# A fused hybrid attention layer on 8 cores: three changes in the order of its setup

## The diff under test

Three things are moved; what is computed is the same. (1) The identity, the far biases (`cfar`) and the flags are loaded after the third slice of w_ada and are waited for with the later constants; silu waits for `cT` and `bcol` alone, and VectorE casts its weight pieces first. (2) ScalarE issues the store of each key tile right behind its copy, in place of SyncE. (3) The casts of the sample's first two chunks leave the setup's weight loop and are issued by GpSimd at the start of the main block (chunks 2 and 3 follow there as before); the transpose of chunk 0 is planned behind tile 0's projections and the transpose of tile 1, in front of its own modulation.

```diff
@@ -278,7 +279,6 @@
             do('cs', c=2 * T + 2)
             do('cs', c=2 * T + 3)
         if T == 0:
-            stream_x(0)
             prep_window_keys(0)
             prep_window_queries(0)
             for qb in range(4):
@@ -287,6 +287,8 @@
             tile_x(1)
         else:
             do('si', T=T)
+        if T == 0:
+            stream_x(0)
         if T < 8:
             do('md', slot=1, j=1, n=512)
             part = stream(2 * T)
@@ -626,7 +628,7 @@
             s_ms = sem("ms")
             s_mu = sem("mu")
             s_kv = sem("kv")
-            n_ca, n_cb = 5, 6
+            n_ca, n_cb = 2, 9
 
             banks = [psA[:, i * 512:(i + 1) * 512] for i in range(4)] + [psB[:, i * 512:(i + 1) * 512] for i in range(3)] + [psC[:, 0:512]]
 
@@ -682,15 +684,15 @@
 
                 lda(cT, cT_d.ap())
                 lda(bcol, bcol_d.ap())
-                lda(identf, ident_d.ap())
-                lda(cfar, dap(relfar_d, 0, [[0, 128], [1, 8]]))
-                lda(flags, dap(flags_d, 0, [[0, 128], [1, 66]]))
                 for dc in range(8):
                     if dc >= 3:
                         e.wait_ge(s_mu, dc - 2)
                     e.dma_start(out=WA[dc % 3][:], in_=wada_d.ap()[dc * 128:(dc + 1) * 128, :]).then_inc(s_wa[dc % 3], 16)
                     weights(dc)
                     if dc == 2:
+                        ldb(identf, ident_d.ap())
+                        ldb(cfar, dap(relfar_d, 0, [[0, 128], [1, 8]]))
+                        ldb(flags, dap(flags_d, 0, [[0, 128], [1, 66]]))
                         ldb(BWf, bw_d.ap())
                         ldb(BDf, bd_d.ap())
                         ldb(maskw, maskw_d.ap())
@@ -709,12 +711,6 @@
                     e.dma_start(out=dap(gate_d, j * 1024, [[1, 128], [128, 8]]), in_=gcol[:, j * 8:(j + 1) * 8],
                                 allow_slow_non_contiguous=True).then_inc(s_gs, 16)
                 for g in range(8):
-                    for h in range(4):
-                        k = g * 4 + h
-                        e.wait_ge(s_ek, k + 1)
-                        r0 = (h * NP[0] + g // 2) * 128
-                        e.dma_start(out=kd_d[0].ap()[r0:r0 + 128, (g % 2) * 512:(g % 2) * 512 + 512],
-                                    in_=KS[k % NKS][:]).then_inc(s_st[k % NKS], 16)
                     for b in range(4):
                         k = g * 4 + b
                         e.wait_ge(s_ev1, k + 1)
@@ -747,6 +743,10 @@
                         if k >= NKS:
                             e.wait_ge(s_st[k % NKS], 16 * (k // NKS))
                         e.copy(out=KS[k % NKS][:], in_=banks[h]).then_inc(s_ek, 1)
+                        e.wait_ge(s_ek, k + 1)
+                        r0 = (h * NP[0] + g // 2) * 128
+                        e.dma_start(out=kd_d[0].ap()[r0:r0 + 128, (g % 2) * 512:(g % 2) * 512 + 512],
+                                    in_=KS[k % NKS][:]).then_inc(s_st[k % NKS], 16)
                     else:
                         e.mul(out=QT[0][:, h * 512:(h + 1) * 512], in_=banks[h], mul=0.125).then_inc(s_ek, 1)
 
@@ -772,8 +772,6 @@
                         e.wait_ge(s_wc['pool'], f - 7)
                         src, dst, n, eng, nth = piece(f + 3)
                         e.dma_start(out=FB[f % NFB][:, 0:n], in_=src).then_inc(s_f2[f % NFB], 16)
-                    if f in (20, 30):
-                        cast_x(1, (f - 20) // 10)
 
             def setup_pe(e):
                 e.wait_ge(s_silu, 1)
@@ -809,14 +807,13 @@
                         ins.then_inc(s_kv, 1)
 
             def setup_dve(e):
-                e.wait_ge(s_ca, 16 * n_ca)
+                for f in (0, 2, 4, 6):
+                    cast1(e, f)
+                e.wait_ge(s_cb, 16 * n_cb)
                 e.tensor_copy(out=identb[:], in_=identf[:])
                 e.tensor_tensor(out=cdiff[:], in0=cfar[:, 0:4], in1=cfar[:, 4:8], op=ALU.subtract).then_inc(s_self, 1)
                 e.tensor_scalar(out=negLR[:], in0=flags[:, 0:2], scalar1=-1.0, scalar2=BIG,
                                 op0=ALU.add, op1=ALU.mult).then_inc(s_self, 1)
-                for f in (0, 2, 4, 6):
-                    cast1(e, f)
-                e.wait_ge(s_cb, 16 * n_cb)
                 e.tensor_tensor(out=lamp[:, 0:64], in0=lamv[:, 0:64], in1=lamv[:, 64:128], op=ALU.mult)
                 e.tensor_tensor(out=lamp[:, 64:128], in0=lamv[:, 128:192], in1=lamv[:, 192:256],
                                 op=ALU.mult).then_inc(s_self, 1)
@@ -850,6 +847,7 @@
                                 in0=dap(BWf, 0, [[8 * 384, 128], [384, 8], [1, 128]]),
                                 scalar1=negLR[:, 1:2], scalar2=None, op0=ALU.add)
                 e.wait_ge(s_mu, 8)
+                e.wait_ge(s_ca, 16 * n_ca)
                 for b in range(2):
                     e.tensor_tensor(out=shf[:, b * 8:(b + 1) * 8], in0=psC[:, b:16:2], in1=bcol[:, 0:8], op=ALU.add)
                     e.scalar_tensor_tensor(out=s1p[:, b * 8:(b + 1) * 8], in0=psC[:, 16 + b:32:2], scalar=1.0,
@@ -1041,6 +1039,9 @@
         def pool_main(e):
             q = Queue(e)
             e.memset(VAW[:], 1.0).then_inc(s_ones, 1)
+            for c in range(2):
+                e.dma_start(out=xb_d[1].ap()[c * 512:(c + 1) * 512, :],
+                            in_=x_d[1].ap()[c * 512:(c + 1) * 512, :]).then_inc(s_cs[8 + c], 16)
             for n, a in enumerate(plan):
                 k = a['k']
                 if k == 'cs':
```

## The computation

```python
def hybrid_layer(x, c, w_in, w_out, w_ada, b_ada, ...):
    mod = jax.nn.silu(c) @ w_ada + b_ada
    shift, scale, gate = jnp.split(mod, 3, axis=-1)
    u = x * (1.0 + scale[:, None]) + shift[:, None]
    proj = u @ w_in
    qa, ka, va, ga, qb, kb, vb, gb = jnp.split(proj, SPLIT_OFFSETS, axis=-1)
    oa = window_gqa(qa, ka, va, sink, rel_bias) * jax.nn.silu(ga)
    ob = diff_attention(qb, kb, vb, lq1, lk1, lq2, lk2, subln_w, rel_bias, lambda_init) * jax.nn.silu(gb)
    h = jnp.concatenate([oa, ob], axis=-1) @ w_out
    return layer_norm(ALPHA * x + gate[:, None] * h, ln_g, ln_b)
...
y_prompt = hybrid_layer(x_prompt)   # 8 x 4096 x 1024
y_sample = hybrid_layer(x_sample)   # 2 x 8192 x 1024
```

## Baseline

| what (slowest core, core 6) | us |
|---|---|
| time of the profiled execution / span of its slowest core | 3858.26 / 3856.7 |
| spans of the eight cores | 3793.2 to 3856.7 |
| SyncE issues the fourth slice of w_ada | 98.49 |
| TensorE's wait before the modulation's matmuls, and their busy time | 88.0, 82.1 |
| VectorE starts to modulate the first group of x | 171.16 |
| last values of the setup copied | 449.05 |
| ScalarE's key copies waiting for earlier key stores to land, in total | 204.8 |
| first loads of keys and values in the main block issued | 457.72 |
| first attention product of the main block | 480.20 |
| SyncE issues the transpose of the prompt's second tile | 536.41 |
| first matmul for the sample's keys | 548.39 |

### Profiler output for the unedited kernel

The page is one execution under the profiler, slowest core; times in us unless marked ns, Lnnn a source line. Parts: engine busy times, 40 slices in busy tenths (PEclk is TensorE's granted clock), DMA queues, the critical chain, the costliest instruction groups (busy, mean ns, idle before and its releaser), DMA issues.

```text
span 3856.7 us, 73905 instructions; the slowest of 8 cores (3793.2 to 3856.7 us)
## 1 busy us (share of the span) xinstructions
PE 3050.2 (79%) x28440; PEld 1763.5 (46%) x28440; DVE 1102.7 (29%) x2593; ACT 2440.2 (63%) x2525; POOL 150.7 (4%) x224
## 2 busy tenths in 40 slices
PE   0924788688888888788888888888888888888875
PEld 0811344344444444444444444455545555555553
DVE  0201123243532434324333343231032113202213
ACT  0000165566657666576665766677987897799885
POOL 0122000000000000000000000000000000000000
PEclk9966899899999999999999999999999999999999
DMA  9999922933324324243142331221231222122211
GB/s 139 239 90 121 121 73 54 95 87 74 113 53 105 97 64 115 60 100 105 47 124 66 78 107 47 80 75 51 74 96 51 70 74 81 45 63 86 67 59 57
DMA packets 330455, 328.17 MB, mean 85 GB/s; under 512 B 236416, under 2 KB 240896, under 8 KB 328192
## 3 DMA queue, kind: packets, MB, share of 16 engines
q1 hardware_dynamic: 319408, 269.29, 30.1%
q0 software_dynamic: 10704, 54.14, 8.7%
HBM read 246.61 MB, written 76.23 MB: 84 GB/s over the span
## 4 chain that ended last, share of the span: by engine, by line
PE 41%; ACT 20%; issue 14%; DVE 11%; DMA 1%; another core or an unknown queue 1%; ACTq 1%; DVEq 0%; SPq 0%
ACT sb_PT L1224 19%; PE ps_psB L1154 13%; PE ps_psA L1089 7%; PE ps_psC L1180 7%; PE ps_psC L1185 7%; PE ps_psC L1195 3%; PE ps_psA L1097 2%; DVE sb_xg L1267 1%; PE ps_psA L1119 1%; DVE sb_FB L1354 1%; PE ps_psC L1142 1%; DVE sb_OBf L1389 1%; DVE sb_OBr L1334 1%; DVE sb_OBr L1409 1%; PE ps_psA L1111 1%
## 5 line engine op out<-in xcount | busy, mean ns | idle before, releaser
L1224 ACT ACTIVATE sb_PT<-ps_psA,sb_cfar 128x1024 bf16<-128x1024 f32 x1280 | 1343.5, 1111 | 668.6 <-PE ps_psA L1089 502.8
L1154 PE MATMUL ps_psB<-sb_VA,sb_PT 128*128 128x129 bf16 x16384 | 1250.4, 224 | 15.6 <-issue 11.1
L1154 PEld LDWEIGHTS ps_psB<-sb_VA,sb_PT 128*128 128x128 bf16 x16384 | 1030.5, 99 | 407.3 <-issue 264.0
L1089 PE MATMUL ps_psA<-sb_QT,sb_KT 64*128 64x512 bf16 x4096 | 747.5, 390 | 285.2 <-ACT sb_PT L1224 261.7
L1224 ACT ACTIVATE sb_PT<-ps_psA,sb_farS 128x1024 bf16<-128x1024 f32 x768 | 799.9, 1110 | 88.6 <-PE ps_psA L1089 84.2
L1089 PEld LDWEIGHTS ps_psA<-sb_QT,sb_KT 64*128 64x128 bf16 x4096 | 193.6, 93 | 730.9 <-issue 679.9
L1180 PE MATMUL ps_psC<-sb_xg,sb_W 128*128 128x512 bf16 x1352 | 396.8, 395 | 71.1 <-DVE sb_xg L1267 67.9
L1185 PE MATMUL ps_psC<-sb_W,sb_xg 128*128 128x512 bf16 x1280 | 364.4, 393 | 59.7 <-DVE sb_VS L1284 43.4
L1195 PE MATMUL ps_psC<-sb_WO,sb_OT 128*128 128x512 bf16 x768 | 221.9, 381 | 37.5 <-DVE sb_OBr L1334 26.6
L1409 DVE COPY sb_OBr<-ps_psB 128x780 f32<-128x780 f32 x48 | 46.3, 965 | 526.7 <-PE ps_psB L1154 526.7
L749 ACT CAST sb_KS<-ps_psA 128x512 bf16<-128x512 f32 x32 | 18.6, 585 | 273.8 <-DMA kd<-sb_KS 204.8
(11 more groups left out here) (104 smaller groups left out, 1831.0 us busy)
## 6 DMA issues: line engine op xcount, KB each, us to landing
sb_VA<-vd SPq DMA_DIRECT2D x256, 260.0 KB, 3.2
sb_KT<-kd SPq DMA_DIRECT2D x256, 256.0 KB, 2.7
xsb<-xs POOLq DMA_DIRECT2D x16, 1024.0 KB, 18.0
sb_FB<-xp SPq DMA_DIRECT2D x32, 512.0 KB, 5.1
yp<-sb_FB SPq DMA_DIRECT2D x32, 512.0 KB, 2.9
sb_WA<-w_ada SPq DMA_DIRECT2D x8, 1536.0 KB, 16.4
vd<-sb_VS POOLq DMA_DIRECT2D x64, 130.0 KB, 4.2
xpb<-xp POOLq DMA_DIRECT2D x8, 1024.0 KB, 28.1
```

The source lines that it names most:

```text
L1089: ins = e.matmul(out=psA[:, (slot * 2 + m) * 512:(slot * 2 + m + 1) * 512], lhsT=KT[m * 64:(m + 1) * 64, kc:kc + 128], rhs=QT[T % 2][m * 6 ...
L1154: ins = e.matmul(out=psB[:, o:o + 129], lhsT=PT[s % 4][:, c * 128:(c + 1) * 128], rhs=VA[:, vc:vc + 129], start=(i == 0 and c % 3 == 0), s ...
L1224: e.activation(out=PT[s % 4][:], in_=psA[:, slot * 1024:(slot + 1) * 1024], func=AF.Exp, bias=col, scale=1.0).then_inc(s_ex, T_.hit('ex', ...
```

## On the chip

The edit cost 1.4% of the run time.

The change made the kernel slower: 3907.59 us against 3846.18 us (medians of four runs each), ratio 1.0144 with a 95% interval of 1.0077 to 1.021.

The account below looks back on a forecast made before the run. The change was taken to act only in the first 550 us, the attention behind being bound by TensorE and ScalarE. 3847 - 23 - 70 + 5 + 20 gave about 3775; predicted 3778 us, range 3725 to 3825.

Parts of the forecast that it names:

- -23: First stage: with the flags wait gone, the modulation ends near 148 instead of 171 us, 23 us saved.
- -70: Key and value loop, 171 to 450 us: taking the casts out brings back about 70 of the 114 us.
- +5: Start of main block: both moved casts join two others while first keys and values load, costing 5 us.
- +20: Main block: the sample's first transpose, issued just before it is needed, makes TensorE stand about 20 us longer.
- eight undisturbed groups: Key and value loop: groups without a cast take 20.1 us each, eight about 165 of the 279 us.
- is moved rather than freed: Key and value loop: weight pieces still compete and DMA reads 90% busy nearly throughout, so work only shifts.
- a clean group: Key and value loop: an undisturbed group, shortened 1 or 2 us at most by taking key stores from SyncE.
- The other side: Whole kernel: DMA already full, little gained, late transpose waits 60 us; about 3870 us, 0.6% slower; no separate chance given.

## Afterwards

### Why the prediction was wrong

The forecast was 3778 us, faster by 69 (its terms, -23, -70, +5 and +20, come to 3779); the kernel came out 1.44% slower. The main cause of the measured outcome: the change took almost nothing off the setup, through which the DMA engines are busy (0.90 to 1.17 of their time before), and put two more casts, four in a row, in front of the loads that the attention first waits for, and a transpose right before its result is needed. On one chip the mean core (the mean span over the cores) lost 27.7 us; 17.0 remained when the key stores were put back to SyncE, so the moved casts with the late transpose are the larger share and the key stores on ScalarE's queue the smaller, 10.7.

- *The modulation was to end near 148 instead of 171 us: -23.* Wrong. With the flags loaded later the matmuls did start 50 us earlier (39.3 for 88.9 us, mean over the cores), but the shift was formed at 171.1 for 171.8. The step that failed was to take the first three slices of w_ada as landed and the flags as what the first matmul waited for. Before the change the flags landed at 84.0 us and the three slices at 88.8, 95.2 and 101.6 (means over the cores), and the row read for TensorE's 88.0 us names w_ada. After it the second slice still came at 94.3; the fourth was issued at 97.5, behind constants that SyncE's queue took from 7 to 97 us to accept, landed at 119.1 (118.0 before), and 51.3 us of matmuls followed it. With only these loads moved the ratio was 0.998 (0.9939 to 1.0022).
- *Taking two casts out of the loop of keys and values was to bring 70 of the 114 us that it takes above eight undisturbed groups.* Wrong. With the casts taken out and the transpose moved, nothing else, the loop's last group came 6.4 us earlier than on the same chip with them (408.3 for 414.7, mean over the cores, one trace each); a second such pair gives 5.5. The step that failed was to read the 57 us issue of one transpose on the slowest core as what a cast costs the loop everywhere. Without any cast that transpose took 26 to 36 us (with the whole change, whose stores ScalarE issues, 35 to 47). Before, it took 47 and 57 on the two cores on which the cast was issued early in it, and 25 to 32 on the other six. That is some 17 and 27 us more than the 30 without a cast on two cores of eight, by this estimate 5.5 us of the mean. Also, the eight groups at 20.1 us were counted against a loop in which 26 weight pieces still had to come. The note that work "is moved rather than freed" stood in the forecast and was not carried into its sum.
- *"Taking the key stores out of SyncE's order shortens a clean group by 1 or 2 us at most."* Wrong in sign. With the stores alone moved to ScalarE the mean core was 13 us slower (8 without one run of 3929.5 us); with all else of the change and the stores put back it was 10.7 us faster than with the whole change. Issued by ScalarE, they go on a queue of their own and no longer in one order with the transposes: the stores' median landing went from 6.7 to 11.2 us, that of the transposes from 15.3 to 19.5. The loop waits for the transposes: TensorE waited 100.6 us for modulated x where it had waited 81.3, though ScalarE's wait for the stores fell from 155.2 to 112.1. The Trainium skill, "DMA: Bandwidth & Descriptors", section "Issuing engines are not separate DMA queues", says that DMAs started by different engines run on the same 16 DMA engines and interleave, and that starting them on several saves only issue time. The runs agree in that both kinds of transfer slowed when they ran side by side, and show a loss on top. That the order which one queue kept was what was lost is likely, and not shown by itself.
- *Both casts at the start of the main block were put at +5.* Right in sign, 17 us in size: the copies of the first window keys and values stood 26.9 us apart instead of 9.7. With two casts instead of four there, in an otherwise unchanged version of the change, they stood 8.4 apart, and loads of values landed in 27.2 and not 44.4 us (median). So four casts in a row did it.
- *For the late transpose TensorE was to stand 20 us longer.* Right mechanism, 10 us: the sample's first modulation started 10.0 us behind the gates' silu instead of beside it. It was between 9.7 and 10.5 in all five kernels with that order, and absent in the three without. The 17.3 and 14.6 us that were summed are medians over the crowded first 620 us; here the two transposes landed in 6 to 9 us each. It was not undone by itself.
- *The other side was named as 3870 us,* with the loop giving back only the casts' own work, the first stage nothing and 60 us lost at the late transpose. The first two came out nearly; the late transpose cost 10, the first loads 17, and the key stores, for which it had no cost, 8 to 13. The measured 3907.59 us lies beyond it.

The terms add up roughly. For the mean core 17 and 10 us in the main block less 6 in the loop make 21, against 20.1 measured with the casts and transpose moved alone; with 8 to 13 for the stores and about nothing for the modulation that is 29 to 34, against 27.7 measured for the whole change on another chip. The 31.6 of the first two traces is near, but it has other parts: there the loop ended level (412.5 for 412.0 us), 26.5 us were lost by the end of tile 0 and 5 behind it, so the stores' cost does not show in that pair. What stays open is why the first comparison has the slowest core worse than the mean: it rose by 40 to 53 us in the runs of 3885.1 and 3898.6 us there (against a median of 3845) and by about 25 on the last chip. Part of it may be chance. Where tile 0 ends, two casts, a transpose of the sample and loads of keys meet. That transpose landed in 57 to 79 us on the three slowest cores of the changed kernel and in 14 to 24 on the other five, and on the slowest TensorE then stood still for 50.8 us; in the kernel before it landed in 35 to 61 us on five cores.

### What to carry to other kernels

Before a wait is taken away, look at what lands next after it: here, with the DMA engines busy 90% or more of the stage, an earlier start only passed the wait to the next load. Two casts of 1 MB moved out of such a stage shortened it by some 6 us, and stores that another queue issued lengthened it. The place that work moves to needs the same question: which load does the next engine wait for there? Take the price of a disturbance from several cores and not from the slowest, which shows the worst coincidence: the 57 us read there were 25 to 32 on most of the others.

### What the runs showed of the hardware

- The queue that issues a store can slow a neighbour. Key stores of 128 KB landed in 6.4 to 7.2 us (mean of the cores' medians) in the four kernels in which SyncE issued them, and in 11.2 to 14.6 us in the four with ScalarE; the setup's transposes in 15.3 to 16.5 us there and 19.5 to 28.6 here. The stores moved the same bytes. The Trainium skill, "DMA: Bandwidth & Descriptors", section "Queues, rings and completion order", has each DMA engine turn between the queues that hold work, a packet at a time. That fits a transpose that slows when a second queue is served beside it; no run here shows the turns themselves.
- A cast of 1 MB that GpSimd issued during a transpose went with a longer issue of that transpose on SyncE's queue: 40 to 57 us on five cores of two kernels whose stores SyncE issued, against 24 to 32 on the eleven on which the cast came in the last 3 us of the issue or later.
- An issue can hold its engine for tens of us: with the whole change (core 3) a load of 33 KB of flags held SyncE's queue for 15.8 us, the 1.5 MB behind it for 30.8, while casts of the prompt and the first weights were in flight, and the fourth slice of w_ada waited behind them.
- The same setup code ended its last group at 397, 412 and 428 us (mean of the cores, in three traces, on two chips at least), and two chips ran the kernel before 32.6 us apart (3828.7 and 3796.1 us, mean core). One trace can't settle a loop's end to better than some 15 us here; the mean core over many runs settles it to 2 or 3.
